# Three inner RMS norms computed in two token halves, with the reciprocal spread by TensorE

**Profiler page.** The page is one execution under the profiler, slowest core; times in us unless marked ns, Lnnn a source line. Parts: engine busy times, 40 slices in busy tenths (PEclk is TensorE's granted clock), DMA queues, the critical chain, the costliest instruction groups (busy, mean ns, idle before and its releaser), DMA issues.

```text
span 1437.9 us, 15998 instructions
## 1 busy us (share of the span) xinstructions
PE 1286.2 (89%) x5900; PEld 1016.6 (71%) x5900; DVE 848.7 (59%) x1104; ACT 472.3 (33%) x616; POOL 326.9 (23%) x270
## 2 busy tenths in 40 slices
PE   4448737879999999998999998999979999999997
PEld 4346635758888888886678895555758888888886
DVE  3989886776556565565536895765365343353442
ACT  1223203143132141222343225777244132231332
POOL 1802520350501404115200000111340502305022
PEclk9769968999999999999999997999999999999998
DMA  8135727345444544442222230000213233223311
GB/s 262 55 95 140 190 74 259 122 164 206 154 153 169 183 159 153 153 156 71 64 84 88 89 98 20 1 1 0 88 30 117 88 95 109 88 88 104 100 59 58
DMA packets 142159, 157.66 MB, mean 110 GB/s; under 512 B 26216, under 2 KB 123680, under 8 KB 142112
## 3 DMA queue, kind: packets, MB, share of 16 engines
q1 hardware_dynamic: 124880, 151.72, 32.7%
q10 hardware_dynamic: 17232, 5.32, 1.8%
HBM read 151.65 MB, written 4.19 MB: 108 GB/s over the span
## 4 chain that ended last, share of the span: by engine, by line
PE 76%; DVE 13%; ACT 4%; ACTq 3%; DMA 2%; issue 1%; POOL 1%; DVEq 0%; SPq 0%; POOLq 0%
PE psum L1510 74%; DVE h_lo L1176 2%; PE psum L1514 1%; DVE w_lo L1164 1%; ACTq L707 1%; DVE bz L968 1%; DVE work L1172 1%; ACT w_hi L721 1%; POOL work L585 1%; DVE ada_acc L997 1%; DVE work L968 1%; DMA ada_ring<-in_ada_w 1%; ACTq L815 1%; DVE bd L1138 1%; DVE s_re L1253 1%
## 5 line engine op out<-in xcount | busy, mean ns | idle before, releaser
L1510 PE MATMUL psum<-h_hi,w_hi 128*128 128x512 f32 x880 | 350.2, 398 | 43.2 <-DVE h_lo L1176 30.9
L1510 PE MATMUL psum<-h_lo,w_hi 128*128 128x512 f32 x880 | 345.7, 393 | 0.0
L1510 PE MATMUL psum<-h_hi,w_lo 128*128 128x512 f32 x880 | 345.4, 392 | 0.0
L721 ACT ACTIVATE w_hi<-w_raw 128x2048 fp32r<-128x2048 f32 x92 | 174.8, 1900 | 357.3 <-PE psum L1510 296.4
L1164 DVE TENSOR_TENSOR w_lo<-w_raw,w_hi 128x2048 fp32r<-128x2048 f32 x92 | 213.3, 2318 | 107.8 <-ACT w_hi L721 107.4
L1510 PEld LDWEIGHTS psum<-h_hi,w_hi 128*128 128x128 f32 x880 | 166.4, 189 | 93.0 <-issue 33.6
L1510 PE MATMUL psum<-a_hi,w_hi 128*128 128x512 f32 x512 | 202.4, 395 | 0.0
L1510 PE MATMUL psum<-a_hi,w_lo 128*128 128x512 f32 x512 | 202.2, 395 | 0.0
L1510 PE MATMUL psum<-a_lo,w_hi 128*128 128x512 f32 x512 | 202.1, 395 | 0.0
L1510 PEld LDWEIGHTS psum<-h_hi,w_lo 128*128 128x128 f32 x880 | 166.1, 189 | 36.2
L1510 PEld LDWEIGHTS psum<-h_lo,w_hi 128*128 128x128 f32 x880 | 166.6, 189 | 34.4
(11 more groups left out here) (269 smaller groups left out, 1563.0 us busy)
## 6 DMA issues: line engine op xcount, KB each, us to landing
w_raw<-in_mlp_w SPq DMA_DIRECT2D x64, 1024.0 KB, 5.3
ada_l_ring<-in_ada_w SPq DMA_DIRECT2D x64, 384.0 KB, 6.1
ada_ring<-in_ada_w SPq DMA_DIRECT2D x40, 384.0 KB, 4.6
w_raw<-in_cd_w_in SPq DMA_DIRECT2D x14, 1024.0 KB, 5.2
ada_first<-in_ada_w SPq DMA_DIRECT2D x24, 384.0 KB, 3.9
w_raw<-in_ab_w_in SPq DMA_DIRECT2D x4, 1024.0 KB, 6.1
w_raw<-in_ab_w_out SPq DMA_DIRECT2D x4, 1024.0 KB, 8.5
w_raw<-in_cd_w_out SPq DMA_DIRECT2D x4, 1024.0 KB, 5.1
```

The costliest lines, as they stand in the source:

```text
L721: act.activation(w_hi[n % 2][:, :, 0:w], raw[n % 2][:, :, 0:w], ACT.Copy).then_inc(hi_ready, 1)
L1510: return nc.tensor.matmul(o, lhsT, rhs, start=start, stop=stop, **kw)
```

**Starting point.**

| what | value |
|---|---|
| time, median of three runs (lowest to highest) | 1439.87 us (1436.99 to 1439.92) |
| span of the profiled execution | 1437.9 us |
| TensorE busy with matmuls | 1286.2 us (89%) |
| VectorE busy | 848.7 us (59%) |
| ScalarE busy | 472.3 us (33%) |
| GpSimd busy | 326.9 us (23%) |
| chain that ended last, by engine | TensorE 76%, VectorE 13%, ScalarE 4% |

**Computes.**

```python
def _rmsnorm(x, g):
    xf = x.astype(jnp.float32)
    y = xf * lax.rsqrt(jnp.mean(xf * xf, axis=-1, keepdims=True) + EPS)
    return (y * g.astype(jnp.float32)).astype(x.dtype)

def _modulate(x, c, g, w, b):
    m = (c @ w + b)[:, None, :]
    shift, scale, gate = jnp.split(m, 3, axis=-1)
    h = _rmsnorm(x, g) * (1.0 + scale) + shift
    return h, 1.0 + gate

# x: (1, 512, 1024); two layers, each a mixer and an MLP
for i in range(2):
    h, gate = _modulate(x, c, norm_g[i, 0], ada_w[i, 0], ada_b[i, 0])
    x = x + gate * (ab_mixer if i == 0 else cd_mixer)(h)
    h, gate = _modulate(x, c, norm_g[i, 1], ada_w[i, 1], ada_b[i, 1])
    x = x + gate * (jnp.square(relu(h @ mlp_w1[i])) @ mlp_w2[i])
return _rmsnorm(x, final_g)
```

**Change tried.** The tokens are cut into two halves of 256 at each inner boundary. The last slot of a sublayer makes the first half of both its tiles, then the second half of both; the first slot of the next sublayer takes all eight channel tiles of the first half of `h`, then those of the second. GpSimd sums the squares of six channel tiles instead of seven, and in the MLP in the last quarter only. TensorE adds the squares with the squares as weights and a column of ones, so that the sums lie with tokens on partitions; ScalarE takes a square root of two columns, VectorE the reciprocal, and multiplies the identity by it; TensorE spreads that diagonal over all partitions with a matrix of ones. VectorE then multiplies `xT` by scale and 1/rms, ScalarE adds the shift and writes the high part, and VectorE writes the low part. The preparation of the second slot's weights stands inside the second half. The loops over MLP quarters have their first quarter (and in layer 0 the last) written out. The core of the diff:

```diff
-SQ = KC - 1
+SQ = KC - 2
+HL = L // 2
...
-        normalise()
-        def quarter(layer, q):
-            t0 = first_tile[MLP[layer]]
-            base_sq, base_own = squares[0], pool_n[0]
-            for i in range(8):
-                if i >= 4:
-                    for r in range(2):
-                        k = (i - 4) * 2 + r
-                        if k == SQ:
-                            continue
-                        pool.wait_ge(dve_drain, drains[t0 + 8 + k][1] + 8 * q)
-                        pool.wait_ge(sumsq_ready, base_sq + k + SQ * q)
-                        if k == 0:
-                            ins = pool.tensor_tensor(sumsq[:, :], xT[:, k, :], xT[:, k, :], ALU.mult)
-                        else:
-                            pool.tensor_tensor(work[3][:, 0:L], xT[:, k, :], xT[:, k, :], ALU.mult)\
-                                .then_inc(pool_own, 1)
-                            pool.wait_ge(pool_own, base_own + k + (SQ - 1) * q)
-                            ins = pool.tensor_tensor(sumsq[:, :], sumsq[:, :], work[3][:, 0:L], ALU.add)
-                        ins.then_inc(sumsq_ready, 1)
         def mlp(layer):
-            with pool.Fori(0, QUARTERS) as q:
-                quarter(layer, q)
-            squares[0] += SQ * QUARTERS
-            pool_n[0] += (SQ - 1) * QUARTERS
+            for k in range(SQ):
+                d = drains[first_tile[MLP[layer] + 8 * (QUARTERS - 1) + 4] + k]
+                square_tile(k, lambda: pool.wait_ge(dve_drain, d[1]))
         mlp(0)
...
+        def boundary(a, following):
+            def square(half, r):
+                act.wait_ge(dve_drain, halves_before(a) + 2 * half + r + 1)
+                if half:
+                    act.wait_ge(sumsq_ready, SQ * a)
+                act.activation(half_square(half, r), xT[:, SQ + r, hs[half]], ACT.Square).then_inc(last_square, 1)
+            def hi(half, k):
+                act.wait_ge(xn_ready, h_count(a, half, k))
+                act.activation(h_hi[:, k, hs[half]], half_scaled(k), ACT.Identity, bias=mods[:, a, k:k + 1])\
+                   .then_inc(hh_ready, 1)
+            def deviation(half):
+                i = 2 * (a - 1) + half
+                act.wait_ge(half_sum, i + 1)
+                act.activation(rms_col[:, 2 * half:2 * half + 2], bank[7][:, 2 * half:2 * half + 2], ACT.Sqrt,
+                               scale=1.0 / D, bias=eps_t[:, 0:1]).then_inc(half_rms, 1)
+            act.preload_act_table(ACT.Sqrt)
+            for half, r in ((0, 0), (0, 1), (1, 0)):
+                square(half, r)
+            deviation(0)
+            act.wait_ge(mods_ready, a + 1)
+            for k in range(KC):
+                if k == 2:
+                    square(1, 1)
+                if k == 5:
+                    deviation(1)
+                hi(0, k)
+            prep(following)
+            for k in range(KC):
+                hi(1, k)
...
+                        if first and i == 0:
+                            act.activation(work[t % 2][:, hs[0]], bank[4 + r][:, hs[0]], ACT.Relu)
+                            act.activation(work[t % 2][:, hs[1]], bank[(t0 + t) % 4][:, hs[1]], ACT.Relu)\
+                               .then_inc(act_drain, 1)
+                        else:
+                            act.activation(work[t % 2][:, 0:L], bank[(t0 + t) % 4], ACT.Relu)\
+                               .then_inc(act_drain, 1)
...
+        def boundary(a, t, following, collect=lambda: None):
+            c = halves_before(a)
+            def residual_half(half, r):
+                if half == 0:
+                    dve.wait_ge(half_done, 2 * (a - 1) + r + 1)
+                else:
+                    dve.wait_ge(tile_done, t + r + 1)
+                k = SQ + r
+                dve.scalar_tensor_tensor(out=xT[:, k, hs[half]], in0=bank[(t + r + 2 * half) % 4][:, hs[half]],
+                                         scalar=mods[:, a - 1, 16 + k:17 + k], in1=xT[:, k, hs[half]],
+                                         op0=M, op1=A).then_inc(dve_drain, 1)
+            def scaled(half, k):
+                if k == 0:
+                    dve.wait_ge(half_rstd, 2 * (a - 1) + half + 1)
+                if k >= 4:
+                    dve.wait_ge(h_ready, h_count(a, half, k - 4))
+                elif half:
+                    dve.wait_ge(h_ready, h_count(a, 0, k + 4))
+                if k >= SQ:
+                    dve.wait_ge(dve_drain, c + 2 * half + k - SQ + 1)
+                dve.scalar_tensor_tensor(out=half_scaled(k), in0=xT[:, k, hs[half]],
+                                         scalar=mods[:, a, 8 + k:9 + k], in1=bank[6 + half][:, hs[half]],
+                                         op0=M, op1=M).then_inc(xn_ready, 1)
+            def lo(half, k):
+                dve.wait_ge(hh_ready, h_count(a, half, k))
+                dve.scalar_tensor_tensor(out=h_lo[:, k, hs[half]], in0=half_scaled(k),
+                                         scalar=mods[:, a, k:k + 1], in1=h_hi[:, k, hs[half]].bitcast(F32),
+                                         op0=A, op1=SB).then_inc(h_ready, 1)
+            def diagonals(half):
+                dve.wait_ge(half_rms, 2 * (a - 1) + half + 1)
+                own(dve.reciprocal(rms_col[:, 4 + 2 * half:6 + 2 * half], rms_col[:, 2 * half:2 * half + 2]))
+                settle()
+                for j in range(2):
+                    ins = dve.tensor_scalar(rstd_diag[:, half, j * P:(j + 1) * P], ident[:, :],
+                                            rms_col[:, 4 + 2 * half + j:5 + 2 * half + j], None, M)
+                    if j:
+                        ins.then_inc(half_diag, 1)
+                    else:
+                        own(ins)
+            for half, r in ((0, 0), (0, 1), (1, 0)):
+                residual_half(half, r)
+            collect()
+            if a == 2:
+                for e in (2, 3):
+                    ada_scale(e, 16)
+                    ada_gate(e, 16)
+            for half in range(2):
+                if half == 0:
+                    diagonals(0)
+                scaled(half, 0)
+                for k in range(KC):
+                    if k + 1 < KC:
+                        scaled(half, k + 1)
+                    if half == 0 and k == 2:
+                        residual_half(1, 1)
+                    if half == 0 and k == 6:
+                        diagonals(1)
+                    if half and k == 4:
+                        prep(following)
+                    lo(half, k)
...
-                    else:
-                        if t == 8:
-                            dve.wait_ge(sumsq_ready, SQ * (1 if layer == 0 else 2 + QUARTERS) + SQ * q)
+                    elif not (last and layer == 0 and i == 7):
...
+        def norm_half(a, half):
+            i = 2 * (a - 1) + half
+            if half == 0:
+                pe.wait_ge(sumsq_ready, SQ * a)
+                if a < 3:
+                    pe.wait_ge(mods_part, 8 * a)
+            pe.wait_ge(last_square, 2 * i + 2)
+            for j in range(2):
+                parts = (sumsq[:, half * HL + j * P:half * HL + (j + 1) * P],
+                         half_square(half, 0)[:, j * P:(j + 1) * P], half_square(half, 1)[:, j * P:(j + 1) * P])
+                for n_, part in enumerate(parts):
+                    last = mm(bank[7][:, 2 * half + j:2 * half + j + 1], part, ones[:, 0:1], n_ == 0, n_ == 2)
+            last.then_inc(half_sum, 1)
+        def rstd_rows(a, half):
+            pe.wait_ge(half_diag, 2 * (a - 1) + half + 1)
+            mm(bank[6 + half][:, hs[half]], ones[:, :], rstd_diag[:, half, :], True, True).then_inc(half_rstd, 1)
...
+        def half_tile(n, t, r, half, moving):
+            tile_free(t + r + 2 * half)
+            for k in range(8):
+                last = product(bank[(t + r + 2 * half) % 4][:, hs[half]], weight(n, k, r * P), moving(k, half * HL, HL),
+                               k == 0, k == 7)
+            return last
+        def last_slot(n, a, moving=h, between=None):
+            t = first_tile[n]
+            for r in range(2):
+                half_tile(n, t, r, 0, moving).then_inc(half_done, 1)
+            if between:
+                between()
+            half_tile(n, t, 0, 1, moving).then_inc(tile_done, 1)
+            norm_half(a, 0)
+            half_tile(n, t, 1, 1, moving).then_inc(tile_done, 1)
+            rstd_rows(a, 0)
+        def first_slot(n, a):
+            t = first_tile[n]
+            slot_ready(n)
+            for half in range(2):
+                if half:
+                    pe.wait_ge(dve_drain, halves_before(a) + 4)
+                for k in range(8):
+                    pe.wait_ge(h_ready, h_count(a, half, k))
+                    for r in range(2):
+                        last = product(bank[(t + r) % 4 if half else 4 + r][:, hs[half]], weight(n, k, r * P),
+                                       h(k, half * HL, HL), k == 0, k == 7)
+                        if half and k == 7:
```

(153 more changed lines are left out.)

21 lines of the change are left out of this document (14 added, 7 removed).

**Forecast.** TensorE was taken to bound the kernel nearly everywhere except at the three inner norms, where the change acts. A net 3 to 4 us from each boundary, about 10 us in all, gave 1430 us, range 1421 to 1437.

**After the run.** The edit cost 0.60% of the run time.

The changed kernel took 1448.86 us in the median of six runs (1447.27 to 1449.98), the kernel before 1439.89 us in six runs beside it: a ratio of 1.0060, 95% interval 1.0044 to 1.0076. It is slower by 9 us; a gain of 10 us was forecast.

What follows compares the result with a forecast made beforehand.

Steps and rivals of the forecast that it cites:

- about 2.5 us remain: Front part of each inner boundary, 9.5 us before: the first half's norm hides under the last half tile, about 2.5 us remaining.
- This gives back about 7 us at each boundary: Front part of the boundary: shortening it from 9.5 us to about 2.5 us gives back about 7 us.
- The back part: First slot up to the second slot, 17.3 us, bound by VectorE: about 18.5 to 19 us, 1 to 2 more.
- The speed of VectorE: Back part: sixteen scaled and sixteen low halves at 0.4 to 0.45 us each, about 14 us.
- The waits for the second half: Back part: one to two microseconds of waiting between the halves for the second 1/rms.
- GpSimd's leaving: Back part: worth much to VectorE, as a low part took 1.65 us beside GpSimd and 0.69 without it.
- The dropped squares in the MLP: MLP quarters: GpSimd's dropped squares lie off the path and should bring nothing.
- The other side: Half operations take 0.55 us instead of 0.43, VectorE needs 4 us more per boundary: about 1444 us; chance of slower 0.06.

**Why the prediction was wrong.**

The kernel has three inner boundaries between sublayers (mixer to MLP, MLP to mixer, mixer to MLP). Each was forecast to gain 3 to 4 us. In the profiled executions the first grew by 8.9 us, the second by 3.9, and the third gained 0.7. The main cause of the 9 us loss: at the first two other work stands ahead of the norm in engines that take their work in order, and so the front's gain was not made there. With the conditioning sums, their collection and the next weights moved behind the norm's first half at those two boundaries alone, the kernel took 1435.8 us beside 1437.8 for the kernel before, 0.9987 of it (0.9971 to 1.0003), where the change as made stands at 1.0060. The second cause: in the first slot of the next sublayer the second half's norm stands between the tiles of the first half. With the sums, root and spread of that norm left out the kernel took 1438.7 us, 1.0007 of the kernel before, and the three boundaries were 10.5 us shorter.

Step by step:

- **From the last product of a sublayer to the first of the next about 2.5 us remain.** Right, at all three boundaries: 2.5 us, where it was 9.8, 9.9 and 9.5.
- **This gives back about 7 us at each boundary, less a little for the halved last slot and the sums in it.** This is the step that failed first. It was read at the third boundary alone and taken for all three, and TensorE's waiting inside the last slot was put at nothing. From its first product to its last, the last slot took 12.7 us instead of 10.7 at the third, 18.1 instead of 10.9 at the second and 23.0 instead of 10.8 at the first. The diff puts the conditioning sums between the half tiles of the first two, and makes the norm's sums wait for their collection: in the first TensorE stood 0.83 us ahead of the conditioning sums and 3.44 ahead of the norm's, in the second 1.83 and 0.69. In the first, VectorE's half residuals came only behind weights that waited for a DMA, and the mean granted clock from the last slot's start to the next sublayer's first product was 0.80 against 0.96 before, which is part of the growth: the last half tile took 4.3 us there and 2.8 at the third boundary. Counted over that stretch, the three boundaries took 25.5, 20.6 and 15.2 us against 20.6, 20.8 and 20.2. (By its own rows the boundary that the prediction read is 26.8 us long, not 26.7; nothing hangs on that.)
- **The back part, from there to the second slot, grows by 1 to 2 us.** This step failed in size. The first slot took 21.4 to 21.7 us instead of 17.3 to 17.4. The speed of VectorE was foreseen well: half operations were forecast at 0.40 to 0.45 us and start 0.40 us apart. The waits for the second half were forecast at 1 to 2 us and came to 4.1 us at the third boundary (0.89 for its square, 2.12 for its root, 1.11 for its spread). At the full clock the slot took 20.0 us with the second norm's sums, root and spread, and 17.3 without them.
- **The clock was left out of the sum.** In the kernel before it fell in the first slots too, to 0.84 to 0.91 in the mean, and they took 17.3 to 17.4 us at each of these values. The halved slots are not indifferent to it: they took 20.0 us at 1.00 in the kernel with the order in front freed, and in the changed kernel 21.4 us at 0.92 and 21.7 at 0.84.
- **GpSimd's leaving helps VectorE.** Right: a low part took 1.65 us beside GpSimd and 0.69 without it, and the low halves now take 0.47 to 0.51 us. On this the Trainium skill, "SBUF — State Buffer", section "SBUF: two separate sides", says that of a VectorE operation with two SBUF inputs and a GpSimd operation that reads SBUF the one that starts first holds a shared port pair for its whole instruction, and the other waits. The trace agrees: the low part of 1.65 us started at 1061.78, when a GpSimd multiplication of 1.52 us had run since 1061.36. With whole first slots on the new path and the order in front freed, the kernel took 1431.7 us, 0.9958 of the kernel before (0.9940 to 0.9976). So the new path is not what lost.
- **The dropped squares in the MLP bring nothing.** Right: 340.2 and 340.1 us.
- **The other side, 1444 us, by half operations of 0.55 us.** Near in time by luck, wrong in mechanism: they took 0.47 to 0.51 us.

That engines keep their order is what both causes come down to. The Trainium skill, "TensorE: Matmul & The Clock Gate", section "Architectural detail: the array is 16× 32×32, not 1× 128×128", says that ScalarE and VectorE are strictly first in, first out, and that TensorE can pull weight loads ahead of products under way. The trace agrees on the first: half residuals whose tiles were done sat behind a low weight tile that waited until 297.2 us, and ScalarE made no high part in the 2.46 us in which it waited for the sums of the second root.

Three things stay open. Which of the two moves at the first boundary, collection or weights, counts for more wasn't tried. What part of the longer last slots the lower clock is, and what part the waiting, wasn't separated. And a halved slot with the second norm made early enough not to be waited for, without leaving it out, wasn't built.

**What to carry to other kernels.**

Before you cost a stage that occurs three times, list at each occurrence what stands ahead of it in each engine's program order; the copy that looks cleanest in the trace is not the model of the others. Splitting a chain in two doesn't by itself hide the second part: its small steps (a square, a root, a spread), put between the tiles of the first part, each stopped the engine in which it waited. Whether they are hidden when issued earlier wasn't tried. Hiding latency by halves and taking work off a shared engine are two changes; here whole slots with the new path beat the kernel before, once the order in front was freed.

**What the runs showed of the hardware.**

The granted clock did not fall the same way for the same code. At the third boundary the idle gaps of TensorE ahead of the first product (1.79 us) and of the fifth tile pair of the second half (2.01 us) were the same in the changed kernel and in the one with the order freed elsewhere; in the first the clock fell to 1.2 GHz behind each of them, and the slot took 21.7 us, in the second it did not fall, and the slot took 20.0. The attention stretch behind the second boundary, untouched by every edit, took 151.7 to 156.2 us in the profiled executions, with mean granted clocks of 0.96 and 0.92. So differences of a few microseconds in one execution's span say little, and stretches have to be compared one by one.
